# Paired expert-weight loads in the first turn, with three small reorderings, in a one-core transformer layer

### What does this kernel compute?

```python
z = n1 @ w_in[i]                       # q, k, v, u, v_raw, two gates
... attention in 3 groups, spatial gating, merged @ w_out[i]
logits = (xt @ w_router + b_router)    # 32 experts
top_val, top_idx = lax.top_k(logits, 4)
...
gu = xe @ w_gate_up[e] + b_gate_up[e]  # for the rows of each expert
glu = jnp.minimum(gu[:, :1024], 7.0)
lin = jnp.clip(gu[:, 1024:], -7.0, 7.0)
act = glu * jax.nn.sigmoid(1.702 * glu) * (lin + 1.0)
y = act @ w_down[e] + b_down[e]
...
h = h + jax.nn.sigmoid(_rmsnorm(h, g_ple[i]) @ w_ple_gate[i]) * (p[i] @ w_ple_proj[i])
out = _rmsnorm(h, g_final)
```

### What does the change do?

In the first turn the loads from the eleventh on (k from 10) become seven loads of 4 MB, each into two slots and issued once both are free; TensorE waits on the semaphore of the even slot alone. The subtraction that splits the last 32 rows of the expert biases moves from GpSimd to VectorE. The routing matmuls of the second block are cut in two halves around the first rank matmuls, and write another PSUM bank. In the tail, the sums of the last pair stand ahead of the gate's first low split, and the second low split stands behind the other block's sums.

```diff
@@ -405,8 +405,14 @@
                     sp.wait_ge(piece_done, W_WO + 3)
                 else:
                     sp.wait_ge(piece_done, len(pieces))
+            elif s % 2:
+                continue
             else:
-                sp.wait_ge(moe_free, TURN + k + 1 - RING)
+                sp.wait_ge(moe_free, TURN + k + 2 - RING)
+                sp.dma_start(ring[:, s:s + 2, :].rearrange("p s n -> p (s n)"),
+                             w_moe[k // LOADS, k % LOADS // 2, :, :, :].rearrange("p s n -> p (s n)")).then_inc(
+                                 moe_in[s], 16)
+                continue
             moe_load(s, k % LOADS, k // LOADS)
         for k in range(0, 2 * LOADS, 2):
             s = SECOND[k % RING]
@@ -484,8 +490,6 @@
         pool.dma_start(lng, a["ln_v_g"][0].partition_broadcast(P)).then_inc(ln_in, 16)
         pool.dma_start(lnb, a["ln_v_b"][0].partition_broadcast(P)).then_inc(ln_in, 16)
 
-        pool.wait_ge(bias_part, 3)
-        pool.tensor_tensor(work[0:E, :], work[0:E, :], bias[0:E, :], ALU.subtract).then_inc(bias_rest, 1)
 
         for b in range(TB):
             root(ln_sq, b + 1, ln_var[:, b:b + 1], ln_ss[:, b:b + 1], ln_rstd[:, b:b + 1], 1.0 / GM, ln_root)
@@ -835,6 +839,8 @@
         eng.wait_ge(ws_in, 32)
         eng.tensor_tensor(wsT, ws_raw, tril_t.unsqueeze(1).to_broadcast([P, GMG, P]), ALU.mult).then_inc(ws_ready, 1)
         low(W_V)
+        eng.wait_ge(bias_part, 3)
+        eng.tensor_tensor(work[0:E, :], work[0:E, :], bias[0:E, :], ALU.subtract).then_inc(bias_rest, 1)
 
         def scores(u):
 
@@ -992,7 +998,7 @@
 
             eng.wait_ge(rstd_ready, 2 + b + 1)
             eng.wait_ge(rt_done, b + 1)
-            link(eng.scalar_tensor_tensor(out=logits[:, b, :], in0=bank(4)[:, b * E:(b + 1) * E],
+            link(eng.scalar_tensor_tensor(out=logits[:, b, :], in0=bank(4 - 2 * b)[:, b * E:(b + 1) * E],
                                           scalar=rstd[:, 2 + b:3 + b], in1=brout, op0=ALU.mult, op1=ALU.add))
             link(eng.max(top_v[:, b, :], logits[:, b, :]))
             link(eng.max_index(top_i[:, b, :], top_v[:, b, :], logits[:, b, :]))
@@ -1135,13 +1141,13 @@
                 eng.wait_ge(comb_added, n * 4)
             eng.tensor_tensor(part, part, bank((2 if b else 6) + k), ALU.add).then_inc(summed, 1)
 
-        gate_low(0)
         last_sum(0, 1, 0)
         last_sum(0, 1, 1)
-        gate_low(1)
+        gate_low(0)
         gate_tokens_low(0, 1, 0)
         last_sum(1, 0, 0)
         last_sum(1, 0, 1)
+        gate_low(1)
         gate_tokens_low(0, 1, 1)
         for c in range(2, 8):
             gate_low(c)
@@ -1391,16 +1397,17 @@
                 last = eng.transpose(bank(2 * b, 2)[:, c * P:(c + 1) * P], h[:, b, c::KC], ident)
             last.then_inc(xT_done, 1)
 
-        def route_to(b):
-
-            for c in range(KC):
+        def route_to(b, cs=range(KC)):
+
+            for c in cs:
                 if c % 4 == 0:
                     eng.wait_ge(xT_ready, KC + 1 + (b and c // 4 + 1))
-                if b and c in (2, 6):
+                if b and c == 6:
                     keep_clock(bank(6), 1)
-                last = eng.matmul(bank(4)[:, b * E:(b + 1) * E], xt_route[:, b, c, :], wr[:, c, :], start=c == 0,
+                last = eng.matmul(bank(4 - 2 * b)[:, b * E:(b + 1) * E], xt_route[:, b, c, :], wr[:, c, :], start=c == 0,
                                   stop=c == KC - 1)
-            last.then_inc(rt_done, 1)
+            if cs[-1] == KC - 1:
+                last.then_inc(rt_done, 1)
 
         def keep_clock(o, times):
 
@@ -1413,13 +1420,15 @@
         eng.wait_ge(wr_ready, 1)
         route_to(0)
         h_transposed(1)
-        keep_clock(bank(6), 3)
+        keep_clock(bank(6), 2)
+        route_to(1, range(0, 4))
+        keep_clock(bank(6), 1)
 
         eng.wait_ge(mask_ready, 1)
         eng.matmul(bank(0)[:, 0:E], before, mask[:, 0, :], start=True, stop=True).then_inc(rank_done, 1)
         eng.matmul(bank(1)[:, 0:E], ones, mask[:, 0, :], start=True, stop=False).then_inc(moe_free, TURN)
         eng.matmul(bank(5)[:, 0:E], ones, mask[:, 0, :], start=True, stop=False)
-        route_to(1)
+        route_to(1, range(4, KC))
 
         def first_gather(b, k):
 
@@ -1472,7 +1481,8 @@
                 k = q * LOADS + m
                 if first:
                     s = ORDER[k % RING]
-                    eng.wait_ge(moe_in[s], 16 * (k // RING + 1))
+                    if k < RING or s % 2 == 0:
+                        eng.wait_ge(moe_in[s], 16 * (k // RING + 1))
                 elif second:
                     s = SECOND[k % RING]
                     if s % 2 == 0:
```

### What did one profiled run look like?

One profiled execution on the slowest core, in us unless ns is written; L12 is line 12 of the kernel. 1 busy time (PEld: TensorE's weight loads), 2 busy tenths in 40 slices (PEclk: granted clock), 3 DMA queues, 4 the chain that ended last, 5 costly groups with the idle time before them and its releaser, 6 DMA issues.

```text
span 1169.7 us, 11892 instructions
## 1 busy us (share of the span) xinstructions
PE 1100.3 (94%) x5049; PEld 508.5 (43%) x5049; DVE 297.9 (25%) x405; ACT 234.3 (20%) x302; POOL 21.1 (2%) x35
## 2 busy tenths in 40 slices
PE   6999999999999999989898989898989899999987
PEld 5977887633333333323232323232323232333335
DVE  4656676521111111112020111111102020202045
ACT  4654734201111010102010201020102010102033
POOL 1200000000000000000000000000000000000001
PEclk9999999999999999999999999999999999999998
DMA  9752477999999999999999999999999999999990
GB/s 320 275 216 108 173 295 289 369 404 428 430 435 431 432 430 434 430 430 432 433 430 430 433 433 430 431 433 434 430 430 431 435 431 431 424 425 429 429 380 37
DMA packets 27611, 449.18 MB, mean 384 GB/s; under 512 B 3103, under 2 KB 6843, under 8 KB 9948
## 3 DMA queue, kind: packets, MB, share of 16 engines
q1 hardware_dynamic: 26144, 444.89, 90.3%
q10 hardware_dynamic: 956, 2.36, 0.6%
q0 software_dynamic: 480, 1.47, 0.3%
HBM read 447.64 MB, written 1.07 MB: 384 GB/s over the span
## 4 chain that ended last, share of the span: by engine, by line
PE 68%; DMA 28%; ACT 1%; DVE 1%; issue 1%; SPq 0%; DVEq 0%; POOLq 0%; POOL 0%; ACTq 0%
PE ps L1494 38%; DMA ring<-in_w_moe 28%; PE ps L1167 6%; PE ps L1169 5%; PE ps L1168 5%; PE ps L1450 5%; PE ps L1531 1%; PE ps L1572 1%; PE ps L1458 1%; ACT stage L721 1%; DMA ring<-in_w_in 1%; PE ps L1250 1%; PE ps L1523 1%; PE ps L1501 1%; DVE h L1108 0%
## 5 line engine op out<-in xcount | busy, mean ns | idle before, releaser
L1494 PE MATMUL ps<-ring,xt 128*64 128x512 f32 x2048 | 458.6, 606 | 29.7 <-DMA ring<-in_w_moe 29.7
L1494 PEld LDWEIGHTS ps<-ring,xt 128*64 128x64 f32 x2048 | 146.4, 139 | 334.6 <-issue 286.3
L1494 PE MATMUL ps<-ring,stage 128*64 128x512 f32 x1024 | 227.0, 595 | 9.5 <-ACT stage L721 9.0
L1094 DVE TENSOR_SCALAR work<-ps 128x512 f32<-128x512 f32 x32 | 22.0, 688 | 444.2 <-PE ps L1494 444.2
L1494 PEld LDWEIGHTS ps<-ring,stage 128*64 128x64 f32 x1024 | 73.6, 137 | 140.6 <-issue 136.7
L716 ACT ACTIVATE work<-work 128x512 f32<-128x512 f32 x32 | 20.0, 626 | 517.9 <-DVE work L1094 517.9
L1108 DVE TENSOR_TENSOR h<-h,ps 128x1024 f32<-128x1024 f32 x30 | 36.6, 1221 | 258.7 <-PE ps L1572 258.2
L809 DVE TENSOR_TENSOR w_lo<-ring,w_hi 128x2048 fp32r<-128x2048 f32 (+1 forms) x29 | 68.2, 2353 | 43.0 <-ACT w_hi L538 42.5
L1167 PE MATMUL ps<-w_hi,x_hi 128*128 128x512 f32 (+1 forms) x160 | 62.0, 388 | 1.6 <-ACT w_hi L538 1.4
L1168 PE MATMUL ps<-w_hi,x_lo 128*128 128x512 f32 (+1 forms) x160 | 60.7, 380 | 0.0
L1169 PE MATMUL ps<-w_lo,x_hi 128*128 128x512 f32 (+1 forms) x160 | 60.7, 379 | 0.0
(11 more groups left out here) (199 smaller groups left out, 812.8 us busy)
## 6 DMA issues: line engine op xcount, KB each, us to landing
ring<-in_w_moe SPq DMA_DIRECT2D x72, 4096.0 KB, 28.4
ring<-in_w_moe SPq DMA_DIRECT2D x47, 2048.0 KB, 20.2
ring<-in_w_in SPq DMA_DIRECT2D x10, 2048.0 KB, 8.4
ring<-in_w_out SPq DMA_DIRECT2D x2, 2048.0 KB, 7.2
ring<-in_w_ple_gate SPq DMA_DIRECT2D x4, 1024.0 KB, 29.4
ring<-in_w_in SPq DMA_DIRECT2D x3, 1024.0 KB, 9.6
ring<-in_w_gmlp_out SPq DMA_DIRECT2D x1, 2048.0 KB, 7.9
ring<-in_w_moe SPq DMA_DIRECT2D x2, 1024.0 KB, 30.6
```

What stands on the lines that cost most here:

```text
L1094: eng.tensor_scalar(glu[:, s, :], bank(s), LIMIT, None, ALU.min).then_inc(glu_ready, 1)
L1494: last = eng.matmul(o[r, :], x[:, r], w[:, e, cw, n0:n0 + BLKN], start=False, stop=stop, skip_group_check=True)
```

### How fast was the old version?

| | |
|---|---|
| time, median of 3 runs | 1170.38 us (1169.65 to 1173.3) |
| profiled execution: its time, its span | 1171.46 us, 1169.7 us |
| TensorE busy | 1100.3 us (94%) |
| VectorE busy | 297.9 us (25%) |
| ScalarE busy | 234.3 us (20%) |
| GpSimd busy | 21.1 us (2%) |
| HBM read | 447.64 MB |
| chain that ended last | TensorE 68%, DMA 28% |
| VectorE split of a weight piece (L809), mean | 2353 ns |
| 4 MB expert loads | 72, median 28.4 us from issue to landing |
| 2 MB expert loads | 47, median 20.2 us from issue to landing |

### What was predicted before the run?

The prediction took the weight stream to bound the kernel from about 494 us; -1.4 + 3.45 - 0.2 - 0.6 = +1.2 us gave 1171.6 us, 8 in 10 between 1168.0 and 1174.3, within 0.3% at 0.81.

### Did it help?

Change in run time: +0.13%.

| | before | after |
|---|---|---|
| median of 20 runs each | 1170.7 us (1169.04 to 1173.3) | 1171.93 us (1169.89 to 1173.8) |
| ratio | | 1.0013, 95% interval [1.0007, 1.0019] |
| span of the profiled execution | 1169.7 us | 1170.8 us |
| first refill of the ring in the first turn issued (2 MB before, 4 MB after) | 234.75 us | 238.09 us |
| last expert weights landed | 1124.94 us | 1126.51 us |

The kernel is slower by 0.13%, 1.5 us by the ratio (the medians themselves lie 1.2 us apart, which is inside the ratio's interval). That is inside the 0.3% forecast.

A forecast was written before the change was run, and what follows sets the result against it.

The forecast's parts named there:

- the three gains: Earlier subtraction on VectorE, split routing matmuls and earlier tail sums: forecast at -1.4, -0.2 and -0.6 us.
- That the stream bounds the end and its restart sets the time: From about 494 us the weight stream bounds the kernel; its last dry spell, bytes after it and a short tail set the end.
- That the load's size gains nothing: Expert weight loads: 4 MB gains nothing over 2 MB, both sizes running at about 430 GB/s.
- The paired wait, 3.45 us, "nothing absorbs this": Weight stream's restart: a 4 MB load waits for two slots, so it slips 3.45 us, all reaching the end.
- strongest rival: Routing split brings 1 us, tail 2 us, a deeper queue partly hides the paired wait: 1166.5 us; faster given 0.09.
- The subtraction moved from GpSimd to VectorE, -1.4 us: Before 59.75 us: TensorE's 1.41 us idle goes, so everything up to the stream's restart comes 1.4 us earlier.
- The routing's order, -0.2 us: Second block's routing: split matmuls wait for transposed rows and push the rank matmul back, so only 0.2 us is gained.
- The sums ahead of the gate splits in the tail, -0.6 us: Tail: last sums start some 2 us earlier, but VectorE's later splits follow without a gap, leaving about 0.6 us.

### Why was the prediction right, and where its terms were off?

**The main cause.** The kernel got 0.13% slower because the first refill of the ring (the ten slots of 2 MB in SBUF that the expert weights pass through) waits for two free slots instead of one, and the weight stream, which bounds the kernel to the end, restarts later. With that load alone split in two again the kernel took 0.9990 of the time of before (interval 0.9981 to 0.9999); with the paired loads alone, 1.0022 (1.0013 to 1.0031); with the same wait at 2 MB a load, 1.0027 (1.0016 to 1.0038). The cost of the wait is 2.6 us, between 1.5 and 3.6. The rest of the change gives 1.05 us back (ratio 0.9991 without the paired loads, 0.9982 to 1.0000), and -1.05 + 2.6 = +1.5 us is what was measured (1.0013). Forecast were +1.2 us and no change within 0.3%, with 1168.0 to 1174.3 us around it. That the sum came this near is in part luck: the wait was put too high by about 0.9 us and the three gains, 2.2 us together, by about 1.1 us, and the two errors nearly cancel. That the kernel stays within 0.3%, 3.5 us, does not hang on that: the wait alone measured 2.6 us.

**That the stream bounds the end and its restart sets the time** was right. A delay seen at 525 us (1.40 us between the traces of the kernel before and of the changed one) is still 1.57 us at the last landing 600 us later: no slack takes it up.

**That the load's size gains nothing** was right: 2 MB loads with the pair's wait cost the same as 4 MB ones, within about 0.1% (1.0027 and 1.0022).

**The paired wait, 3.45 us, "nothing absorbs this".** The forecast took the time in which one slot is consumed for the added wait and had all of it reach the end. The issue did slip by that much, from 234.75 to 238.09 us, but the step was mis-sized: part of it is absorbed. The times give 2.6 us, with an interval that 3.45 is still just inside; the traces show it more sharply. The windows before the change, 377 GB/s from 230 to 235 us and 308 from 235 to 240, were read as a stream that had run dry and was waiting for a free slot. That is so for most of it: the rate was down to 197 GB/s in the microsecond from 234 us. But the last load queued ahead of the refill landed only at 236.9 us, when the refill, issued at 234.75 us, had been in the queue for 2.1 us. The changed kernel shows such an end by itself: 295, 33 and 0 GB/s in the microseconds from 232, 233 and 234 us, and the load landed at 235.0. I read this as DMA engines that run out one after another, so that only some of them idle. For the last of them the refill was early by 2 us, and a part of the added 3.4 us went into that margin. The forecast had named this, a queue deeper than read that hides part of the wait, within its strongest rival, but put nothing of it into the sum. Counted from the landing of that last queued load to the landing that TensorE first waits for, near 523 us, the stream took 286.2 to 286.9 us in four kernels whose refill waits for one slot, 288.6 in two that wait for two slots with a full clock in the routing, and 290.0 in two that wait for two with a fallen one. So the pair costs about 2.0 us with a full clock; with the fall it costs 3.1 us against the kernel with single loads that had the fall too (286.9 us). The 2.6 us of the times lie between the two. The Trainium skill, DMA: Bandwidth & Descriptors, section Queues, rings and completion order, has one ring on each of 16 DMA engines for such a queue and a single copy split over up to 16 of them. This case's trace agrees in that the rate was 197 GB/s in the microsecond from 234 us while a load was still on its way for 2.9 us more from there; no view here shows the engines one by one.

**The subtraction moved from GpSimd to VectorE, -1.4 us.** The mechanism was right in each piece: 3.35 us on VectorE against an estimate of 3.4, the next split back from 5.17 to 2.27 us, and the 1.41 us of idle time gone. From the start of the weight split ahead of it, at about 49 us, to the landing of the last load queued before the restart it took 188.1 to 188.3 us in the three traces with the subtraction on GpSimd and 186.3 to 186.9 in the five with it on VectorE, so 1.2 to 2.0 us. Timed alone it gave 0.8 us, with an interval from 1.9 us faster to 0.2 slower, so its size at the end stays open. The slow split had begun at 54.48 us, 3.1 us into the 6.08 of the GpSimd operation, and ended 2.2 us after it. In the kernel whose 2 MB loads wait in twos it began 2.20 instead of 3.01 us ahead of the end of the GpSimd operation, took 4.36 instead of 5.17 us and again ended 2.2 us after it. The Trainium skill, SBUF — State Buffer, section Who interferes with whom, has a VectorE instruction with two SBUF inputs contend with a GpSimd instruction that reads SBUF, and calls the ports that the two engines share an exclusive lock. The traces agree, as waiting until 57.5 us and then 2.3 us of work end at 59.8 and the split ended at 59.65.

**The routing's order, -0.2 us.** It is 0.03 us. From the transposes of the second block of tokens to the first expert matmul it takes 12.43 us in the new order and 12.46 in the old, both with a full clock. The first half of the second block's routing has to wait 0.25 us for ScalarE's copy, and the first rank matmul, behind it, starts 2.94 us after the transposes instead of 1.83. What the halves save behind it is used up by that: the first gather starts 4.56 us after the transposes instead of 4.59.

**The sums ahead of the gate splits in the tail, -0.6 us.** From the last landing of weights to the end it took 44.7 to 44.8 us in the old order and 44.3 to 44.4 in the new one: 0.4 us. The sums do start earlier, 8.3 us behind the last landing instead of 10.1, but VectorE is then the chain from there to the third gate split.

**What the prediction left out** was TensorE's clock. It fell to half in the routing in three of the eight traces, twice with the new order of the routing matmuls and once with the old one, and then cost about 1.7 us on the way to the first expert matmul (the first gather took 3.62 us instead of 1.96). Where the refill is issued ahead of the landing of the last queued load, nearly all of this is hidden (286.9 us from that landing to the one that TensorE first waits for with the fall and single loads, in one trace, 286.2 to 286.7 without the fall in three); with the paired wait it is paid (290.0 against 288.6, two traces each). So in these traces the paired load does not only cost a wait, it takes away the margin that had covered the clock's fall. Whether the new order makes the fall more frequent is not settled by two traces of three against one of five; with the old order put back the changed kernel timed the same (1.0012 against 1.0013).

### What carries over to other kernels?

Where a stream bounds the rest of a kernel, what counts is by how much its next load is issued ahead of the landing of the last one in the queue; a load into two buffers is issued one buffer later, so the first load after a full ring should be the smallest, and the coarse ones can follow. A low rate in a window does not say that all of a queue is through: take the issue and the time to landing of its last load as well. And compare one trace with another only behind a place where the clock can fall, or read several: here a single pair put the first expert matmul 0.1 us apart where the mechanism was worth 1.6.

### What did the runs show of the hardware?

- In the changed kernel TensorE's granted clock fell to 0.50 behind a stretch in which the profile counts it 95% to 100% busy (4.75 of 5.00 us from 215 to 220 us), with matmuls of 32 and 128 columns and a few fillers of 512. The kernel in which only the first pair of loads is single has the identical routing and kept 1.00 through it, with the same 4.75 of 5.00 us.
- One VectorE operation of 2.29 us took 5.17 us beside a GpSimd operation of 6.08 us, and both operations read two SBUF tensors. Begun 0.81 us later against the end of the GpSimd operation, it took 4.36 us, 0.81 less.
- A 2 MB load issued 2.1 us ahead of the landing of the last queued one landed 10.0 us later, one issued 0.5 us ahead of it 7.4 us later, and one issued 1.1 us behind it 7.2 us later. Counted from the landing of the last queued load, the landing that TensorE first waits for came 0.2 to 0.7 us sooner with the refill 2.0 to 2.1 us ahead (286.2 to 286.7 us, three traces) than with it 0.5 us ahead (286.9, one trace).
- The rate of a queue fell 2 us and more ahead of the landing of its last load: 295, 33 and 0 GB/s in the microseconds from 232, 233 and 234 us, with the landing at 235.0 us.
